# Last gate tile in token halves, mLSTM tables earlier, last residual tile amid the low halves at three norms

**Trace summary.** How to read it: one execution, slowest core, us unless ns; L and a number is a source line. 1 busy time by engine, 2 the same in 40 slices (tenths; PEclk the granted TensorE clock), 3 DMA queues, 4 the chain that set the end, 5 groups by cost and what they waited for, 6 DMA issues and landing times.

```text
span 3848.8 us, 44162 instructions
## 1 busy us (share of the span) xinstructions
PE 3626.1 (94%) x17330; PEld 2972.6 (77%) x17330; DVE 2126.0 (55%) x2140; ACT 921.1 (24%) x1022; POOL 1014.5 (26%) x457
## 2 busy tenths in 40 slices
PE   7888999999899999998999999998999999989997
PEld 4677878887787887777788888886778888867875
DVE  7588551265752664444421221245469888876646
ACT  3355221121122332311210000013331222224221
POOL 0000434333243222233344443433100000013432
PEclk9899999999899999999999999998999999999998
DMA  3234313352135655643111111113433555573421
GB/s 129 66 90 130 98 44 115 101 167 66 33 108 144 159 160 141 172 107 109 44 49 49 44 49 49 46 62 108 154 122 129 158 160 162 154 238 114 142 88 60
DMA packets 538866, 415.58 MB, mean 108 GB/s; under 512 B 33352, under 2 KB 496584, under 8 KB 538720
## 3 DMA queue, kind: packets, MB, share of 16 engines
q1 hardware_dynamic: 477168, 293.94, 27.8%
q10 hardware_dynamic: 61552, 119.65, 8.3%
HBM read 291.00 MB, written 120.16 MB: 107 GB/s over the span
## 4 chain that ended last, share of the span: by engine, by line
PE 83%; DVE 8%; ACT 3%; DVEq 3%; DMA 2%; issue 1%; SPq 1%; ACTq 0%; POOL 0%; POOLq 0%
PE proj_ps L445 72%; ACT stage L473 1%; DVE Hlo L592 1%; DVE Hlo L594 1%; PE mix_ps L696 1%; PE mix_ps L1472 1%; DVEq L552 1%; PE proj_ps L1483 1%; DVE AUX L675 1%; PE mix_ps L702 0%; PE proj_ps L2096 0%; PE mix_ps L658 0%; DVEq L673 0%; DVE AUX L540 0%; PE proj_ps L2097 0%
## 5 line engine op out<-in xcount | busy, mean ns | idle before, releaser
L445 PE MATMUL proj_ps<-Hhi,w_hi 128*128 128x512 f32 x4144 | 1330.2, 402 | 115.3 <-DVE Hlo L592 59.7
L445 PE MATMUL proj_ps<-Hlo,w_hi 128*128 128x512 f32 x4144 | 1292.4, 393 | 0.0
L445 PE MATMUL proj_ps<-Hhi,w_lo 128*128 128x512 f32 x4144 | 1287.6, 392 | 0.0
L412 POOL TENSOR_TENSOR w_hi<-w_raw,zero_col 128x1024 fp32r<-128x1024 f32 (+2 forms) x225 | 428.0, 1902 | 2751.4 <-PE proj_ps L445 1597.0
L445 PEld LDWEIGHTS proj_ps<-Hhi,w_hi 128*128 128x128 f32 x4144 | 774.1, 190 | 313.2 <-issue 82.7
L445 PEld LDWEIGHTS proj_ps<-Hlo,w_hi 128*128 128x128 f32 x4144 | 787.0, 190 | 168.8
L445 PEld LDWEIGHTS proj_ps<-Hhi,w_lo 128*128 128x128 f32 x4144 | 785.8, 190 | 168.8
L415 POOL TENSOR_TENSOR w_lo<-w_raw,w_hi 128x1024 fp32r<-128x1024 f32 (+2 forms) x225 | 584.4, 2597 | 32.0
L1113 DVE SCALAR_TENSOR_TENSOR WORK<-WORK,param_cols 128x1024 f32<-128x1024 f32 x240 | 308.3, 1285 | 20.2 <-issue 0.9
L473 ACT ACTIVATE stage<-proj_ps 128x1024 f32<-128x1024 f32 x112 | 130.2, 1163 | 600.9 <-PE proj_ps L445 599.9
L530 DVE TENSOR_TENSOR XT<-XT,proj_ps 128x1024 f32<-128x1024 f32 (+1 forms) x64 | 78.0, 1219 | 326.4 <-PE proj_ps L445 326.4
(11 more groups left out here) (420 smaller groups left out, 3439.7 us busy)
## 6 DMA issues: line engine op xcount, KB each, us to landing
w_raw<-in_w_in SPq DMA_DIRECT2D x101, 512.0 KB, 4.4
w_raw<-in_sgu_w_in SPq DMA_DIRECT2D x24, 512.0 KB, 3.7
w_raw<-in_w_out SPq DMA_DIRECT2D x24, 512.0 KB, 4.2
w_raw<-in_w_gate SPq DMA_DIRECT2D x22, 512.0 KB, 3.9
w_raw<-in_w_up SPq DMA_DIRECT2D x22, 512.0 KB, 3.8
w_raw<-in_s_w_in SPq DMA_DIRECT2D x16, 512.0 KB, 4.2
WORK<-mid_acs SPq DMA_DIRECT2D x8, 1024.0 KB, 16.4
mid_qkv<-stage ACTq DMA_DIRECT2D x16, 512.0 KB, 4.9
```

The source lines that it names most:

```text
L412: nc.gpsimd.tensor_tensor(whi[slot][:, 0:kt, :], w, zero_col[:, 0:1].unsqueeze(2).to_broadcast([P, kt, P]), ALU.add)
L445: mm = nc.tensor.matmul(ps[:, h * HALF:(h + 1) * HALF], a[slot][:, k, :], b[:, at + k, h * HALF:(h + 1) * HALF], start=(k == 0 and n == 0) ...
```

**Timings so far.**

- median of 3 runs: 3851.16 us (3848.92 to 3854.87)
- profiled execution, its own time: 3850.53 us
- its span in the profile: 3848.8 us
- TensorE matmul busy: 3626.1 us, 94%
- VectorE busy: 2126.0 us, 55%
- GpSimd busy: 1014.5 us, 26%
- ScalarE busy: 921.1 us, 24%
- mean granted TensorE clock: 0.972 of full speed

**Task.**

```python
def rmsnorm(x, g):
    y = x * lax.rsqrt(jnp.mean(x * x, axis=-1, keepdims=True) + EPS)
    return y * g

def third_block(x, p, ...):
    h = rmsnorm(x, norm_g)
    proj = h @ w_in                       # xa, za, ub, gb, zb, gates
    xc = silu(causal_depthwise_conv(xa))
    q = blockdiag(xc, wq); k = blockdiag(xc, wk); v = blockdiag(xa, wv)   # 256 blocks of 4 x 4
    gif = concatenate([q, k, v]) @ w_if + b_if
    ...                                   # mLSTM over chunks, a second branch, merge
    x = x + merged @ w_out
    ple_gate = sigmoid(rmsnorm(x, ple_norm_g) @ w_ple_gate)
    x = x + (p @ w_ple) * ple_gate
    return rmsnorm(x, final_g)
```

**Patch.** Four edits. In `add_deferred` (three norms) VectorE makes the low halves of tiles 0 to 3, adds the last residual tile, then makes the other four, where it made seven before the addition. In `norm_deferred_pe` the column sums move from ahead of the last quarter of the first tile to behind the first quarter of the second, and the spread one quarter later. The mLSTM tables are made inside `norm_merged_dve`, ahead of the wait for the second spread, and their transfers no longer wait for the finished norm; TensorE writes the small products that are made from them to another part of PSUM. The last gate tile and the last norm are done in two halves of 512 tokens, the output is stored in halves.

```diff
@@ -544,14 +544,16 @@
             b = plan.nb[norm]
             dve.drain()
             nc.vector.memset(nsq[0], 0.0).then_inc(S("sq_added"), 1)
+            def low_halves(ns):
+                for n in ns:
+                    split_lo(dve, norm, n, XT[:, n, :], col(norm, n))
             for k in range(KT):
                 if k == KT - 1:
-                    for n in range(k):
-                        split_lo(dve, norm, n, XT[:, n, :], col(norm, n))
+                    low_halves(range(KT // 2))
                 add_tile(dve, name, k // 2, k % 2, subchunks=subchunks)
                 dve.drain().then_inc(hf_ready, 1)
                 if k == KT - 1:
-                    split_lo(dve, norm, k, XT[:, k, :], col(norm, k))
+                    low_halves(range(KT // 2, KT))
                 square_add(dve, b, k)
 
         def add_merged(dve, name, norm):
@@ -723,11 +725,11 @@
         def norm_deferred_pe(pe, name, stage):
             b = plan.nb[name]
             for part in range(4):
-                if part == 3:
-                    sum_pe(pe, b, 0, nsq[0])
                 pe_tile(pe, stage, 0, 0, part=part)
             for part in range(4):
                 if part == 1:
+                    sum_pe(pe, b, 0, nsq[0])
+                if part == 2:
                     spread_pe(pe, b, 0, nsq[1], SEQ)
                 pe_tile(pe, stage, 0, 1, part=part)
 
@@ -775,6 +777,8 @@
             dve.wait_ge(S("rstd_spread"), b["rstd_spread"] + 1)
             normalise(dve, name, PS[:, SEQ:2 * SEQ], lambda k: mn_g[:, k:k + 1])
             diagonal_dve(dve, b, 1, mn_sq, nrs)
+            if name == "norm_g3":
+                mlstm_tables_dve(dve)
             dve.wait_ge(S("rstd_spread"), b["rstd_spread"] + 2)
             nc.vector.tensor_copy(nrs, PS[:, 0:SEQ])
             dve.drain().then_inc(S("norm_applied"), 1)
@@ -782,25 +786,6 @@
         def scale_x(dve, name, k):
             nc.vector.scalar_tensor_tensor(out=XT[:, k, :], in0=XT[:, k, :], scalar=col(plan.nb[name]["first"], k), in1=nrs,
                                            op0=ALU.mult, op1=ALU.mult)
...
 
 
         (sgu_ws, sgu_wT, sgu_lg, sgu_lb, sgu_bs, sgu_v, sgu_u, sgu_vn, sgu_Y, sgu_g1, sgu_g2) = carve(*[1024] * 8, KT * SEQ, *[1024] * 2)
@@ -1045,10 +1030,11 @@
                 act.wait_ge(stored[u], 16 + 16 * ((plan.u + 1 - u) // 2))
 
         def epilogue_sync(sp):
-            for k in range(KT):
-                sp.wait_ge(S("xt_scaled"), k + 1)
-                sp.dma_start(out[k * P:(k + 1) * P, :], XT[:, k, :]).then_inc(S("out_stored"), 16)
-            sp.wait_ge(S("out_stored"), 16 * KT)
+            for h in range(2):
+                for k in range(KT):
+                    sp.wait_ge(S("xt_scaled"), h * KT + k + 1)
+                    sp.dma_start(out[k * P:(k + 1) * P, token_half(h)], XT[:, k, token_half(h)]).then_inc(S("out_stored"), 16)
+            sp.wait_ge(S("out_stored"), 32 * KT)
 
 
         PAD, NB, QS = CONV_B - 1, 3, ML_DH ** -0.5
@@ -1078,8 +1064,9 @@
         cb_u0, cb_u1, cb_a0, cb_a1, cb_sum, ml_rcol, ml_en, ml_st = take(SEQ + PAD, SEQ + PAD, SEQ, SEQ, SEQ, 32, 32, 60, start=0)
         B3 = at3[0]
         cb_u, cb_a = [cb_u0, cb_u1], [cb_a0, cb_a1]
-        mp_x0, mp_x1, mp_xc0, mp_xc1, mp_xs0, mp_xs1, mp_q, mp_k, mp_v, mp_bd, mp_G, mp_wif, mp_w, mp_mask, mp_b4 = take(
-            1028, 1028, *[1024] * 7, 3072, 128, 192, 192, 32, 1, start=B3)
+        mp_x0, mp_x1, mp_xc0, mp_xc1, mp_xs0, mp_xs1, mp_bd, mp_G, mp_wif, mp_w, mp_mask, mp_b4, mp_q, mp_k, mp_v = take(
+            1028, 1028, *[1024] * 4, 3072, 128, 192, 192, 32, 16, *[1024] * 3, start=B3)
+        mp_b4 = mp_b4[:, 0:1]
         mp_x, mp_xc, mp_xs = [mp_x0, mp_x1], [mp_xc0, mp_xc1], [mp_xs0, mp_xs1]
         mp_bdT, mp_acc0, mp_acc1 = take(3072, SEQ, SEQ, start=0)
         mp_acc = [mp_acc0, mp_acc1]
@@ -1148,7 +1135,6 @@
             for m in range(2):
                 load_tile(sp, "xa", 0, m)
             sp.wait_ge(proj_done, plan.p["xa"]["t0"] + 2)
-            sp.wait_ge(S("norm_applied"), plan.nb["norm_g3"]["norm_applied"] + 1)
             for m, n in enumerate(("wq_3", "wk_3", "wv_3", "wq_turned", "wk_turned", "wv_turned")):
                 sp.dma_start(mp_w[:, m * 32:(m + 1) * 32].rearrange("p (k o) -> p k o", k=KT),
                              t[n][0].rearrange("(k g) i o -> (g i) k o", k=KT)).then_inc(S("mixer_consts"), 16)
@@ -1212,7 +1198,7 @@
         def tail_lo(dve, m):
             weight_lo(dve, nc.vector, TAIL0 + m)
 
-        def mlstm_prep_dve(dve):
+        def mlstm_tables_dve(dve):
             dve.wait_ge(S("mixer_consts"), CONSTS["mlstm"])
             bd4 = lambda ap, m: ap[:, m * SEQ:(m + 1) * SEQ].rearrange("p (k g o) -> p k g o", k=KT, g=32)
             w4 = lambda m: mp_w[:, m * 32:(m + 1) * 32].rearrange("p (k o) -> p k o", k=KT).unsqueeze(2).to_broadcast([P, KT, 32, 4])
@@ -1225,6 +1211,8 @@
             for m in range(3):
                 i = nc.vector.tensor_tensor(bd4(mp_bd, m), w4(m), mask, ALU.mult)
             i.then_inc(S("mp_bd"), 1)
+
+        def mlstm_prep_dve(dve):
             t0 = plan.p["xa"]["t0"]
             for k in range(KT):
                 acc = mp_acc[k % 2]
@@ -1301,10 +1289,10 @@
             bd = lambda ap, m, k: ap[:, m * SEQ + k * P:m * SEQ + (k + 1) * P]
             wif = lambda m, k: mp_wif[:, (m * KT + k) * 8:(m * KT + k) * 8 + 8]
             for k in range(KT):
-                o = PS[:, 16 * k:16 * k + 8]
+                o = PS[:, SEQ + 16 * k:SEQ + 16 * k + 8]
                 nc.tensor.matmul(o, bd(mp_bdT, 0, k), wif(0, k), start=True, stop=False)
                 nc.tensor.matmul(o, bd(mp_bdT, 1, k), wif(1, k), start=False, stop=True)
-                mm = nc.tensor.matmul(PS[:, 16 * k + 8:16 * k + 16], bd(mp_bdT, 2, k), wif(2, k), start=True, stop=True)
+                mm = nc.tensor.matmul(PS[:, SEQ + 16 * k + 8:SEQ + 16 * k + 16], bd(mp_bdT, 2, k), wif(2, k), start=True, stop=True)
             mm.then_inc(S("mp_G_ps"), 1)
             pe_tile(pe, "xa", 0, 1, alone=True)
             pe.wait_ge(S("mp_bd"), 2)
@@ -1401,7 +1389,7 @@
             act.wait_ge(S("norm_applied"), plan.nb["norm_g3"]["norm_applied"] + 1)
             xa_tile(0)
             act.wait_ge(S("mp_G_ps"), 1)
-            nc.scalar.activation(mp_G, PS[:, 0:P], ACT.Copy).then_inc(S("mp_G"), 1)
+            nc.scalar.activation(mp_G, PS[:, SEQ:SEQ + P], ACT.Copy).then_inc(S("mp_G"), 1)
             xc_tile(0)
             xs_tile(0)
             xa_tile(1)
@@ -1820,32 +1808,119 @@
         def ple_gate_dve(dve):
             b = plan.nb["final3"]
             t0 = plan.p["ple_gate"]["t0"]
-            for k in range(KT + 1):
-                if k < KT:
-                    dve.wait_ge(proj_done, t0 + k + 3)
-                    nc.vector.tensor_tensor(pl_g[:, k, :], PP[(t0 + k) % 2][:, :], nrs, ALU.mult).then_inc(psum_free, 1)
-                if k:
-                    gated_add(dve, b, k - 1)
-                else:
-                    nc.vector.memset(nsq[0], 0.0).then_inc(S("sq_added"), 1)
+            nc.vector.memset(nsq[0], 0.0).then_inc(S("sq_added"), 1)
+            for k in range(KT - 1):
+                gate_scale(dve, t0, k, 0, slice(0, SEQ))
+                if k == 0:
                     dve.wait_ge(S("ple_in"), 16)
-
-        def gated_add(dve, b, k):
-            x, g = XT[:, k, :], pl_g[:, k, :]
-            dve.wait_ge(S("ple_gates"), k + 1)
-            nc.vector.tensor_tensor(g, g, pl_p[:, k, :], ALU.mult)
+                gated_add(dve, k, 0, slice(0, SEQ))
+                square_add(dve, b, k)
+
+        def gate_scale(dve, t0, k, h, at):
+            dve.wait_ge(proj_done, t0 + k + h + 3)
+            nc.vector.tensor_tensor(pl_g[:, k, at], PP[(t0 + k) % 2][:, at], nrs[:, at], ALU.mult).then_inc(psum_free, 1)
+
+        def gated_add(dve, k, h, at):
+            x, g = XT[:, k, at], pl_g[:, k, at]
+            dve.wait_ge(S("ple_gates"), k + h + 1)
+            nc.vector.tensor_tensor(g, g, pl_p[:, k, at], ALU.mult)
             dve.drain()
             nc.vector.tensor_tensor(x, x, g, ALU.add).then_inc(S("gated_added"), 1)
-            square_add(dve, b, k)
 
         def ple_gate_act(act):
             b = plan.nb["final3"]
-            for k in range(KT + 1):
-                if k < KT:
-                    act.wait_ge(psum_free, plan.p["ple_gate"]["t0"] + k + 3)
-                    nc.scalar.activation(pl_g[:, k, :], pl_g[:, k, :], ACT.Sigmoid).then_inc(S("ple_gates"), 1)
-                if k:
-                    square_act(act, b, k - 1)
+            for k in range(KT - 1):
+                gate_act(act, k, 0, slice(0, SEQ))
+                square_act(act, b, k)
+
+        def gate_act(act, k, h, at):
+            act.wait_ge(psum_free, plan.p["ple_gate"]["t0"] + k + h + 3)
+            nc.scalar.activation(pl_g[:, k, at], pl_g[:, k, at], ACT.Sigmoid).then_inc(S("ple_gates"), 1)
+
+        token_half = lambda h: slice(h * HALF, (h + 1) * HALF)
+        last_k = KT - 1
```

(95 more changed lines are left out.)

**Outcome.** Change in run time: -1.3%.

The change took the kernel from 3851.93 us (median of 4 runs, 3848.92 to 3854.87) to 3803.18 us (4 runs, 3800.62 to 3805.57), a ratio of 0.9873 with a 95% interval of 0.9859 to 0.9887. The profiled execution took 3802.75 us, its span is 3801.0 us (3848.8 before), and the mean granted TensorE clock is 0.977 (0.972 before). The gain of 48.7 us is larger than the forecast 34 us, and the time lies 6 us under the forecast range.

What follows compares the result with a forecast made beforehand. The prediction took TensorE, busy for 94% of the span, as the bound, so time could be won only where it waits. Norms 11.3, tables 13 and tail 9.7 made 34 us off 3851.2: 3817 us, between 3809 and 3827.

Steps and rivals of the forecast that it cites:

- The term for the norms: At three norms TensorE stops before the column sums for the last square; all 11.3 us of waiting should go.
- Order and place: At the norm before the last stage, last square's add ends at an estimated 3727, sums wanted only at about 3731.
- Tables: mLSTM tables: earlier transfers make the three TensorE needs ready near 2625, before its 13.3 us wait began; 13 us go.
- Tail: Last gate tile and norm in halves, half-size steps 0.65 us: last scaling near 3835.3 instead of 3845.0, 9 to 10 us less.
- The way to slower: Narrow steps cost as much as full ones, tail 12 us longer, waits reappear elsewhere: about 3863 us; chance of slower 0.02.

**Why the prediction was too small.**

The forecast was 3817 us, 34 us less than before, as a sum of three removed waits. The kernel took 3803.18 us, 48.7 us less. The waits at the norms and ahead of the mLSTM tables vanished and the tail became shorter, as forecast. What the sum left out is the time behind a wait: TensorE runs at its lower clock level for some us after it, and that time is won too when the wait goes. The term for the norms was therefore mis-sized by nearly half, 11.3 us where the traces show 21.8, and this makes up most of the 14.7 us between forecast and measurement.

**Norms: forecast 11.3 us, measured 21.8 between the traces and 20.3 by taking the edits back.** The prediction held that time can be won only where TensorE waits, and took the three stops in front of the column sums (3.8 us each) as the whole price. That step failed. Nearly half of the gain lay where TensorE was busy, behind the stops: at the third norm the granted clock was 0.60 in the sums and 0.72 in the half tile behind them, and 1.00 in sums and products once the stop was gone. The sums shrank from 3.1 to 1.7 us and 24 full products from 7.7 to about 5.6, so a stop of 3.8 us had cost 7.3. Taking back the norm edits alone gave 20.3 us back, 3823.49 us. That the clock fell because of the stop, and not because of the sums alone, was shown by filling the stops: with 16 products that nobody reads in each and no work taken away, the clock stayed at 1.00, and the three norms took 11.3 us less than with empty stops (6.3 us by the medians of the whole kernel, 3817.17 against 3823.49). The sums seem to have a part in the price all the same: behind a stop of 3.5 us between full products, in another stage, the surplus was about 1.9 us, behind the stops in front of the sums 3.5. The slow stretch behind the stops is the main cause of the surplus. The row with the wait was right; the prediction did not look at the granted clock of the rows behind it.

The Trainium skill describes the same in its page TensorE: Matmul & The Clock Gate, in the section "HAM oscillation — how this bites in real kernels": waits between bursts of products that are long enough let the clock fall, and the next burst starts slow. The trace agrees, with 0.60 and 0.72 behind a stop and 1.00 without one.

**Order and place: right.** The prediction had the last square added some 4 us before the sums are asked for. In the trace after the change the add ends at 3696.0 and the sums start at 3699.5. With the old place of the sums alone put back a 2.0 us stop stayed at each norm, and the kernel took 3816.47 us; with the old order on VectorE alone put back, a 1.1 us stop and 3810.00 us. Both edits are needed, and the place of the sums is the larger.

**Tables: forecast 13 us, measured 15.3 between the traces and 15.6 by taking them back.** The prediction had the three tables that TensorE needs ready before it asks for them, and the other three delaying the scale copy and ScalarE without harm. Both held: the tables were ready at 2608.8 against 2611.2, and there is no wait of TensorE between 2600 and 2660. The surplus is again the clock. Behind the 13.3 us wait the 24 groups of small products ran at 0.50 and took 10.4 us; without it they begin at full clock and take 7.6. The next tile takes 13.5 us instead of 12.7: in both traces the clock comes back inside that tile, after the change later, with a mean of 0.81 against 0.86. The kernel with the tables alone taken back took 3818.75 us.

**Tail: forecast 9 to 10 us, measured 9.0 between the traces and 10.6 by taking it back (3813.76 us).** The prediction let the first token half of the last gate tile and the last norm run ahead of the second. That held. Half-size steps were put at 0.65 us and took 0.69 to 0.74 on VectorE; the last scaling ended at 3798.4 in a trace that is 38.8 us ahead by then, about 2 us later than forecast; the last store ended 2.6 us behind the last scaling, not 3.8. The two errors partly cancel, by luck.

**The way to slower** (narrow steps as dear as full ones, waits reappearing elsewhere) did not occur: 0.74 us against 1.28 us for a scaling, and no new wait at the low halves or behind ScalarE.

What stays open: some 2 us of the gain, and the 3 to 5 us of the filled stops that the whole kernel did not keep. Builds differ by such amounts in stages that they share: the sums and the spread of the norm ahead of the tables, whose code no run changed, took 11.5 us before, 9.9 after and 8.3 with the norm edits taken back, with a granted clock of 0.74, 0.93 and 1.00 in the sums.

**What to carry to other kernels.**

Price a stop of TensorE from the waits and from the granted clock of the stretches right behind it; here the slow stretch behind a stop of 3.8 us cost 3.5 us more, in a kernel whose TensorE is busy 94% of the span. A reduction made of narrow products belongs where its input has long been ready, so that full products run up to it and on behind it without a stop. When a step is moved, move its consumer too: either half of the pair alone left a stop at each norm, of 2.0 or of 1.1 us.

**What the runs showed of the hardware.**

- Stops of 3.8 and 2.0 us in front of the 16 narrow sums were followed by the lower clock at all three norms, in each of the three traces that have them; a stop of 1.1 us in front of full products was not: 1.00 ahead of it, in it and behind it.
- Between full products, a stop of 3.5 us in the stage ahead of the tables was followed by the lower clock before (0.87 over the next 12.7 us) and after the change (0.87 over 12.8 us). One of 2.8 us at the start of the projection ahead of the third norm was not in these two traces (1.00), but was with the norm edits taken back (0.72 over the next 6 us): the same stop can cost nothing in one build and over 1 us in another.
- The clock also falls with no stop: in the tables' 24 small products, 8 columns wide and back to back after full products, the start-to-start time of one rose from 0.22 to 0.43 us within the 7.6 us, with TensorE busy all the time. At the norm ahead of the tables, 32 narrow sums behind full products had a mean granted clock of 0.74 in the trace of before and 1.00 in that with the norm edits taken back; the 16 narrow sums of the other norms, with no stop ahead of them, kept 1.00.
- The Trainium skill, in TensorE: Matmul & The Clock Gate, Part 1, tells of a gate that follows how busy the engine is. As the profile counts busy, the measurement says otherwise, and it decides: an engine shown as busy for 7.60 of 7.60 us in the small products had a mean granted clock of 0.67.
- Runs of one build scatter, and the slower ones mostly had the lower mean granted clock: with 2.0 us stops 3819.95 us at 0.975 and 3807.88 us at 0.978, in the kernel before 3856.79 us at 0.969 and 3844.87 us at 0.973. With the 3.8 us stops filled, four runs lay between 3816.08 and 3817.32 us. That the same stop is followed by the lower clock in one execution and not in another is a likely cause of the scatter, but not a shown one.
